# A ring of four split weight units and a later turn of the activations in a mixture-of-experts trunk

**Profiler page.** One profiled execution on the slowest core, in us unless ns is written; L12 is line 12 of the kernel. 1 busy time (PEld: TensorE's weight loads), 2 busy tenths in 40 slices (PEclk: granted clock), 3 DMA queues, 4 the chain that ended last, 5 costly groups with the idle time before them and its releaser, 6 DMA issues.

```text
span 1368.6 us, 17326 instructions
## 1 busy us (share of the span) xinstructions
PE 1323.0 (97%) x6404; PEld 1082.3 (79%) x6404; DVE 1155.5 (84%) x963; ACT 951.6 (70%) x879; POOL 72.3 (5%) x133
## 2 busy tenths in 40 slices
PE   8999999999999999999999999999999999999998
PEld 7776888888877887777777777777777777778887
DVE  6897655556889989999989999898999898899886
ACT  5676544446776777777777777777777777777775
POOL 2120920000200000000000000000000000000000
PEclk9999999999999999999999999999999999999999
DMA  8743765555299899999999999999999999999980
GB/s 302 265 133 92 252 204 193 184 185 166 81 363 335 306 341 359 366 390 394 379 388 354 346 381 382 392 381 391 357 359 362 385 393 389 336 395 368 354 311 31
DMA packets 197860, 422.46 MB, mean 309 GB/s; under 512 B 13064, under 2 KB 37392, under 8 KB 197776
## 3 DMA queue, kind: packets, MB, share of 16 engines
q1 hardware_dynamic: 197776, 421.35, 84.8%
HBM read 420.27 MB, written 1.05 MB: 308 GB/s over the span
## 4 chain that ended last, share of the span: by engine, by line
PE 76%; DVE 15%; ACT 5%; issue 2%; SPq 1%; DMA 1%; POOL 0%; ACTq 0%; DVEq 0%; POOLq 0%
PE ps L344 20%; PE ps L346 19%; PE ps L345 19%; DVE w_lo L324 11%; PE ps L952 5%; ACT w_hi L307 4%; PE ps L950 3%; PE ps L929 1%; PE ps L1092 1%; PE ps L932 1%; PE ps L1105 1%; PE ps L949 1%; PE ps L1111 1%; DMA raw<-in_attn_w_qkv_dram 1%; PE ps L1112 1%
## 5 line engine op out<-in xcount | busy, mean ns | idle before, releaser
L324 DVE TENSOR_TENSOR w_lo<-raw,w_hi 128x2048 fp32r<-128x2048 f32 x382 | 871.1, 2290 | 128.8 <-ACT w_hi L307 125.6
L307 ACT ACTIVATE w_hi<-raw 128x2048 fp32r<-128x2048 f32 x385 | 734.9, 1916 | 223.2 <-PE ps L346 203.6
L344 PE MATMUL ps<-w_hi,xe 128*128 128x512 f32 x392 | 156.3, 399 | 1.7 <-DVE w_lo L324 1.5
L346 PE MATMUL ps<-w_hi,xe 128*128 128x512 f32 x392 | 153.1, 391 | 0.0
L345 PE MATMUL ps<-w_lo,xe 128*128 128x512 f32 x392 | 152.8, 390 | 0.0
L344 PE MATMUL ps<-w_hi,h_t_hi 128*128 128x512 f32 x360 | 141.0, 392 | 2.2 <-DVE w_lo L324 2.2
L345 PE MATMUL ps<-w_lo,h_t_hi 128*128 128x512 f32 x360 | 140.2, 390 | 0.0
L346 PE MATMUL ps<-w_hi,h_t_lo 128*128 128x512 f32 x360 | 140.2, 389 | 0.0
L344 PE MATMUL ps<-w_hi,xb 128*128 128x512 f32 x336 | 135.2, 402 | 4.1 <-DVE w_lo L324 3.5
L346 PE MATMUL ps<-w_hi,xb 128*128 128x512 f32 x336 | 131.3, 391 | 0.0
L345 PE MATMUL ps<-w_lo,xb 128*128 128x512 f32 x336 | 131.0, 390 | 0.0
(11 more groups left out here) (321 smaller groups left out, 1890.4 us busy)
## 6 DMA issues: line engine op xcount, KB each, us to landing
raw<-in_moe_w_gate_dram SPq DMA_DIRECT2D x112, 1024.0 KB, 7.1
raw<-in_moe_w_up_dram SPq DMA_DIRECT2D x111, 1024.0 KB, 7.4
raw<-in_moe_w_down_dram SPq DMA_DIRECT2D x111, 1024.0 KB, 7.2
raw<-in_attn_w_qkv_dram SPq DMA_DIRECT2D x11, 1024.0 KB, 12.8
raw<-in_ffn_w_gate_dram SPq DMA_DIRECT2D x11, 1024.0 KB, 5.4
raw<-in_ffn_w_up_dram SPq DMA_DIRECT2D x11, 1024.0 KB, 5.4
raw<-in_ffn_w_down_dram SPq DMA_DIRECT2D x11, 1024.0 KB, 5.0
raw<-in_ple_w_gate_dram SPq DMA_DIRECT2D x8, 1024.0 KB, 5.3
```

The lines of the kernel that those rows point to most:

```text
L307: nc.scalar.activation(w_hi[:, u % SPLIT, :], raw_slot(u), ACT.Copy).then_inc(hi_ready, 1)
L324: nc.vector.tensor_tensor(w_lo[:, u % SPLIT, :], raw_slot(u), w_hi[:, u % SPLIT, :].bitcast(F32), ALU.subtract).then_inc(lo_ready, 1)
L344: nc.tensor.matmul(out, x[0], w[0], start=first, stop=False)
L346: return nc.tensor.matmul(out, x[1], w[0], start=False, stop=last)
```

**Starting point.**

| | before |
|---|---|
| time, median of three | 1371.45 us |
| profiled execution: time, span | 1370.36 us, 1368.6 us |
| TensorE matmuls (PE) | 1323.0 us, 97% |
| VectorE (DVE) | 1155.5 us, 84% |
| ScalarE (ACT) | 951.6 us, 70% |
| DMA, mean over the span | 309 GB/s |
| granted TensorE clock | 1.0 |
| chain that ended last | PE 76%, DVE 15%, ACT 5% |

**Reference program.**

```python
def swiglu(xn, w_gate, w_up, w_down):
    return (jax.nn.silu(xn @ w_gate) * (xn @ w_up)) @ w_down

def moe_swiglu(xn, w_router, w_gate, w_up, w_down):
    ...
    out = jnp.zeros_like(xn)
    for e in range(N_EXPERTS):
        ye = swiglu(xn, w_gate[e], w_up[e], w_down[e])
        out = out + gates[..., e:e + 1].astype(xn.dtype) * ye
    return out
```

**Patch.** From the first pair on, the ring of split units has four slots; the fourth is a new buffer, `w_more`, on the place of `extra_raw`, whose two extra raw slots are not needed any longer by then. To let the slot be `u % 4`, unit numbers of the pairs are raised by two experts' worth, and the counts waited for are lowered by as much (`rounds`); units of the tail are renumbered likewise (`U_TAIL`). ScalarE and VectorE split one unit further ahead (`AHEAD + 1`) in the pairs and in the last turn. TensorE turns the hidden activations of the block before behind the second gate unit, not the first, and ScalarE and VectorE take them up one unit later.

```diff
+U_PAIR = U_TURN - 2 + 2 * PER_EXPERT
+U_TAIL = U_PAIR + 2 + PER_EXPERT
+DEEP = SPLIT + 1
...
-        extra_raw = sb("extra_raw", [P, EXTRA * UNIT])
+        with nc.sbuf_tensor("extra_raw", [P, EXTRA * UNIT], F32) as extra_raw:
+            pass
+        w_more = sb("w_more", [P, 2, UNIT], F32R)
...
+        def rounds(u, k):
+            return PER_EXPERT * k - (2 * PER_EXPERT if u >= U_PAIR else 0)
+
+        def split_at(u):
+            if u >= U_PAIR:
+                at = u % DEEP
+                return (w_more[:, 0, :], w_more[:, 1, :]) if at == SPLIT else (w_hi[:, at, :], w_lo[:, at, :])
+            return w_hi[:, u % SPLIT, :], w_lo[:, u % SPLIT, :]
...
             if u >= SPLIT:
-                nc.scalar.wait_ge(unit_used, u - SPLIT + 1 + PER_EXPERT * k)
+                deep = u >= U_PAIR and not (isinstance(k, int) and k == 0 and u < U_PAIR + 2 + SPLIT)
+                nc.scalar.wait_ge(unit_used, u - (DEEP if deep else SPLIT) + 1 + rounds(u, k))
...
                             gate_or_up(u + 2 * n + half, n, half, x, g, k, few)
-                            if n == 0 and half == 0:
+                            if n == 0 and half == 1:
                                 if f == 0 and e == 0:
                                     pe.wait_ge(xe_lo_ready, 6 + 2 * k)
                                 transpose_hidden(g - 1, k, few=e == 1)
...
                     for n in range(4 if first and f == 0 and e == 0 else 6):
-                        split_hi(u + n + AHEAD, k)
+                        split_hi(u + n + AHEAD + 1, k)
...
-                        if n == 1:
-                            hidden_hi(g - 1, k, few=e == 1)
                         if n == 2:
+                            hidden_hi(g - 1, k, few=e == 1)
                             silus(g, u + 1, k)
...
-                        split_lo(u + n + AHEAD, k)
+                        split_lo(u + n + AHEAD + 1, k)
...
-                        if n == 1:
+                        if n == 2:
                             hidden_lo(g - 1, k, few=e == 1)
...
+            split_hi(U_PAIR + 2 + AHEAD)
             pair(0, first=True)
...
-            split_hi(U_TURN + AHEAD, turns)
...
-            split_lo(U_TURN + AHEAD, turns)
```

More of the change, by code:

```diff
@@ L72 @@
 EXTRA_TURNS = 10
-U_PAIR = U_TURN - 2
+U_PAIR = U_TURN - 2 + 2 * PER_EXPERT
+U_TAIL = U_PAIR + 2 + PER_EXPERT
+DEEP = SPLIT + 1
 def trunk(nc, dram):
@@ L278, in load_wait @@
             else:
-                eng.wait_ge(landed[ring(u) % RAW], 16 * (ring(u) // RAW + 1) + 16 * (PER_EXPERT // RAW) * k)
+                eng.wait_ge(landed[ring(u) % RAW], 16 * (ring(u) // RAW + 1) + 16 * (rounds(u, k) // RAW if isinstance(k, int) else PER_EXPERT // RAW * (k - 2)))
         def pick_of(e, tt):
@@ L295, in split_hi @@
             if u >= SPLIT:
-                nc.scalar.wait_ge(unit_used, u - SPLIT + 1 + PER_EXPERT * k)
+                deep = u >= U_PAIR and not (isinstance(k, int) and k == 0 and u < U_PAIR + 2 + SPLIT)
+                nc.scalar.wait_ge(unit_used, u - (DEEP if deep else SPLIT) + 1 + rounds(u, k))
+            hi = split_at(u)[0]
             if by is not None:
@@ L302, in split_hi @@
                     cols = slice(width * c, width * c + width)
-                    last = nc.scalar.activation(w_hi[:, u % SPLIT, cols], raw_slot(u)[:, cols], ACT.Copy,
+                    last = nc.scalar.activation(hi[:, cols], raw_slot(u)[:, cols], ACT.Copy,
                                                 scale=column(n, c0 + c))
@@ L306, in split_hi @@
                 return
-            nc.scalar.activation(w_hi[:, u % SPLIT, :], raw_slot(u), ACT.Copy).then_inc(hi_ready, 1)
+            nc.scalar.activation(hi, raw_slot(u), ACT.Copy).then_inc(hi_ready, 1)
         def split_lo(u, k=0, by=None):
-            nc.vector.wait_ge(hi_ready, u + 1 + PER_EXPERT * k)
+            nc.vector.wait_ge(hi_ready, u + 1 + rounds(u, k))
+            hi, lo = split_at(u)
             if by is not None:
@@ L317, in split_lo @@
                     cols = slice(width * c, width * c + width)
-                    last = nc.vector.scalar_tensor_tensor(out=w_lo[:, u % SPLIT, cols], in0=raw_slot(u)[:, cols],
+                    last = nc.vector.scalar_tensor_tensor(out=lo[:, cols], in0=raw_slot(u)[:, cols],
                                                           scalar=column(n, c0 + c),
-                                                          in1=w_hi[:, u % SPLIT, cols].bitcast(F32),
+                                                          in1=hi[:, cols].bitcast(F32),
                                                           op0=ALU.mult, op1=ALU.subtract)
@@ L323, in split_lo @@
                 return
-            nc.vector.tensor_tensor(w_lo[:, u % SPLIT, :], raw_slot(u), w_hi[:, u % SPLIT, :].bitcast(F32),
+            nc.vector.tensor_tensor(lo, raw_slot(u), hi.bitcast(F32),
                                     ALU.subtract).then_inc(lo_ready, 1)
         def split_wait(eng, u, k=0):
-            eng.wait_ge(lo_ready, u + 1 + PER_EXPERT * k)
+            eng.wait_ge(lo_ready, u + 1 + rounds(u, k))
         def load(eng, u, view, k=0):
@@ L338, in load @@
                 before_it = ring(u) - RAW
-                split_wait(eng, before_it if before_it < U_WIDE and u < U_PAIR else before_it + EXTRA, k)
+                before_it += EXTRA if before_it >= U_WIDE else 0
+                eng.wait_ge(lo_ready, before_it + 1 + rounds(u, k))
             eng.dma_start(dst, view).then_inc(landed[ring(u) % RAW], 16)
@@ L350, in weights @@
             at = c * width + n0
-            return w_hi[:, u % SPLIT, at:at + n], w_lo[:, u % SPLIT, at:at + n]
+            hi, lo = split_at(u)
+            return hi[:, at:at + n], lo[:, at:at + n]
         def acts(c, tt):
@@ L517, in _ @@
             for half, view in enumerate(down_views(e, FB - 1)):
-                load(sp, U_TURN + half, view, turns)
-            load_ple(1, U_TURN + 2, turns)
+                load(sp, U_TAIL + half, view, turns - 1)
+            load_ple(1, U_TAIL + 2, turns - 1)
             out = dram["out"][0].rearrange("(t p) d -> p t d", p=P)
@@ L1271, in _ @@
             for half in range(2):
-                down(U_TURN + half, FB - 1, half, JF + FB - 1, 1, turns, end=half == 1, h_t=(a_hi, a_lo))
+                down(U_TAIL + half, FB - 1, half, JF + 2 * FB - 1, 1, turns - 1, end=half == 1, h_t=(a_hi, a_lo))
             def last_scatter(n, tt):
@@ L1285, in next_part @@
             def next_part():
-                return project_part(1, *next(parts), U_TURN + 2)
-            unit(U_TURN + 2, turns)
+                return project_part(1, *next(parts), U_TAIL + 2)
+            unit(U_TAIL + 2, turns - 1)
             next_part()
@@ L1303, in _ @@
             last.then_inc(unit_used, 1)
-            gates(1, U_TURN + 3, turns)
+            gates(1, U_TAIL + 3, turns - 1)
         @block.scalar
@@ L1309, in used @@
             def used(u, k=0):
-                act.wait_ge(unit_used, u + 1 + PER_EXPERT * k)
+                act.wait_ge(unit_used, u + 1 + rounds(u, k))
             scratch = [tmp[:, 512:1024], tmp[:, 1024:1536], tmp[:, 1536:2048], xe[:, 0:512]]
@@ L1682, in pair @@
                             result_hi(u - 1, 0, k, free=not first)
-                        if n == 1:
+                        if n == 2:
                             hidden_hi(g - 1, k, few=e == 1)
-                        if n == 2:
                             silus(g, u + 1, k)
@@ L1736, in _ @@
                 else:
-                    used(U_TURN + 1, turns)
+                    used(U_TAIL + 1, turns - 1)
                 nc.scalar.activation(y_hi[:, 512 * n:512 * n + 512], ps[:, 3 + n, :], ACT.Copy).then_inc(y_hi_ready, 1)
-            split_hi(U_TURN + 1 + AHEAD, turns, by=(5, 0))
+            split_hi(U_TAIL + 1 + AHEAD, turns - 1, by=(5, 0))
             transposed_hi(5)
-            split_hi(U_TURN + 2 + AHEAD, turns, by=(5, 4))
+            split_hi(U_TAIL + 2 + AHEAD, turns - 1, by=(5, 4))
             square_norm(5, turns)
[L1744 to L1747, removed]
+            split_hi(U_TAIL + 3 + AHEAD, turns - 1, by=(5, 0))
+            split_hi(U_TAIL + 4 + AHEAD, turns - 1, by=(5, 4))
+            sigmoids(1, 0, U_TAIL + 4, turns - 1)
+            sigmoids(1, 1, U_TAIL + 6, turns - 1, tiles=(0,))
             act.wait_ge(resid_ready, 18)
             for h, bank in enumerate((GATE_BANKS[1][3], GATE_BANKS[1][0])):
-                used(U_TURN + 5 + h, turns)
+                used(U_TAIL + 5 + h, turns - 1)
                 nc.scalar.activation(sig[1][:, 256 * h:256 * h + 256], ps[:, bank, 0:256], ACT.Sigmoid,
@@ L1765, in used @@
             def used(u, k=0):
-                dve.wait_ge(unit_used, u + 1 + PER_EXPERT * k)
+                dve.wait_ge(unit_used, u + 1 + rounds(u, k))
             def norm_mean(n, tt):
@@ L2431, in _ @@
             pairs = dve.value_load(more[0:1, 1:2], min_val=0, max_val=EXTRA_TURNS // 2) + 3
```

(9 more changed lines are left out.)

**Predicted.** TensorE sets the pace, except for pauses at down units of 64-slot experts once per pair of blocks. About 32 us in reach less 9 us for remaining pauses and transfers gave 23 us: 1348 us, between 1337 and 1360 us.

**Outcome.** New time over old: 0.9742, so faster.

| | before | after |
|---|---|---|
| time, median | 1371.4 us | 1335.68 us (1335.17 to 1336.29, 4 runs) |
| ratio to before | | 0.9742, interval 0.9725 to 0.9759 |
| span of the profiled execution | 1368.6 us | 1333.4 us |
| TensorE matmuls / weight loads (PE / PEld) | 97% / 79% | 98% / 81% |
| VectorE, ScalarE | 84%, 70% | 86%, 71% |

A forecast was written before the change was run, and what follows sets the result against it.

The forecast's parts named there:

- about 32 us in reach: Over the stretch, two groups of matmuls: 23.4 us of TensorE idle time plus 4.5 and 3.6 us of longer matmuls.
- That the pauses come from the ring's depth and not from VectorE's speed: Down units of 64-slot experts: VectorE lacks places to work ahead, not throughput; a fourth place covers the pause.
- I take 9 us off for both: Pairs: 9 us deducted from the 32 us for pauses that stay at added-up results and for transfers, leaving 23 us.
- a pause that the forecast had expected there in kind: Two blocks per pair of experts that also add results: a few microseconds of pauses should stay.
- The average demand is nearer 387 GB/s: Pairs: a plain period without pauses asks for 411 GB/s, but slower periods with gathers lower the average to about 387.
- this lead of the raw ring: Pairs: the raw ring evens out in part the transfer demand of periods without pauses; no separate size given.
- The last turn has nothing to give: Last turn: TensorE is busy 123.39 us of 124, so no gain there.
- The way to the other side: Late activations in the last turn, and pauses returning as waits for raw weights: about 1376 us; chance of slower 0.05.
- Turning the activations a unit later costs nothing in the pairs: Pairs: down units use older activations, so the later turn costs nothing and moves no work.

**Why the forecast had the right cause and too small a gain.**

The forecast was 1348 us, 1337 to 1360; measured were 1335.7 us.

The step that failed was a size, "about 32 us in reach": the removed pauses were worth about 41 us. The table adds up the steps between the starts of the same 3572 matmuls in three traces, from 496 to 1306 us in the kernel before. Each step is put down to the matmul that it ends with. In the last column the down units load only half of their bytes, which frees the kernel after from the limit of the transfers.

| steps that end with, us | before | after | after, fewer bytes |
|---|---|---|---|
| down units of the 64-slot experts (336) | 108.3 | 76.2 | 76.2 |
| gate and up units of the 128-slot experts (1008) | 237.8 | 231.1 | 228.9 |
| adding up an expert's result (56) | 12.7 | 15.5 | 15.5 |
| all (3572) | 809.5 | 774.4 | 770.8 |

The forecast counted the first group with 20.0 us of idle time and 4.5 us of longer matmuls, 24.5 us; it gave 32.1 us. It counted the second with 7.0 us; it gave 6.7 us, or 8.9 us without the limit of the transfers. 32.1 and 8.9 are the 41.0 us.

The main cause is the fourth slot. Before the change a split slot was free again too late for the short units. In the kernel before, timeline at 903 to 909 us, ScalarE begins the high half for the first down unit when the last matmul of the second gate unit, at 903.60 us, is done; VectorE's low half follows, and TensorE, which needs 3.6 us for the two up units of eight matmuls, stands still:

```profile
903.60 0.39 PE L346 MATMUL ps<-w_hi,xe 128*128 128x512 f32 x1
904.09 1.92 ACT L307 ACTIVATE w_hi<-raw 128x2048 fp32r<-128x2048 f32 x1 [0.81 <-PE ps L346]
906.04 6.78 DVE L324 TENSOR_TENSOR w_lo<-raw,w_hi 128x2048 fp32r<-128x2048 f32 x3 [0.32 <-ACT w_hi L307]
```

From 903.60 us to 908.39 us, the first down matmul, are 4.79 us, where the matmul of the gate unit and the two up units are 17 steps of 0.23 us, 3.9 us. A fourth slot starts this chain one unit earlier. With four slots, the splits moved ahead, but the old turning place the kernel took 1338.9 us; with the later turning place and three slots 1372.9 us; with four slots, the later turning place, but the old order of the splits 1341.4 us; before it took 1371 us. So the slot is the main cause, with 29 us or more. Beside it the splits moved ahead add about 6 us, and the later turning place about 3 us, which the overlapping intervals leave unproven.

Point by point:

- That the pauses come from the ring's depth and not from VectorE's speed was right. Halving the loads of the down units in the kernel before changed neither time (1370.95 us) nor pauses, and a VectorE that was busy 29.27 us in a period of 32.42 us is busy 29.11 us in one of 31.16 us.
- "About 32 us in reach" was too small by 9 us and was the step that failed. I had added up TensorE's idle time and its longer matmuls. But a matmul's recorded 0.39 us runs past the start of the next, 0.23 us later, and covers the beginning of every pause. The pause recorded as 0.77 us is a step of 1.16 us instead of 0.23, a loss of 0.93 us, so that 0.16 us were missed in each of some 40 pauses of the down units. Steps between starts were the right measure. With them the removed pauses of both groups come to 41.0 us (table above). The Trainium skill, Perfetto Trace Analysis, section "Identifying the Most-Contended Engine", warns that the busy share of matmuls is a poor measure of how near TensorE is to its limit, and names the busy share of weight loads as a better one. The trace agrees: from a plain period before to one with the transfers relieved, matmuls go from 31.39 us of 32.42 us (97%) to 100%, weight loads from 25.09 us (77%) to 24.98 us of 30.04 us (83%), and the period gets 7% shorter.
- "I take 9 us off for both", pauses that VectorE leaves and transfers, was too much by about 3 us. TensorE waits 3.1 us for the low half of an expert's result in two blocks that add results, a pause that the forecast had expected there in kind; the steps grew by 2.8 us. It was there with the transfers relieved, and it was gone with the old order of the splits. The limit of the transfers cost 2.9 us by the medians (1335.7 us against 1332.8 us with the loads of the down units halved) and 3.6 us by the last line of the table (774.4 against 770.8). Together these are about 6 us, and 41 less 6 is the 35 us that the span fell.
- "The average demand is nearer 387 GB/s" was too low. In the 630.7 us that 20 periods took with the transfers relieved, their 240 units would have asked for 399 GB/s, above the flat 394 GB/s that the transfers reached. The kernel after took its units at 396 GB/s, so that the raw ring filled most of the gap. Landings went from 7.1 to 11.1 us. With six raw slots instead of seven the kernel took 1342.6 us, 7 us more, and its periods ask for 393 GB/s. The forecast had named this lead of the raw ring; it, and not a lower demand, kept the cost small.
- "The last turn has nothing to give" held: from its first matmul to the end were 151.3 us before and 151.2 us after. The way to the other side, activations turned late in the last turn, didn't occur.
- "Turning the activations a unit later costs nothing in the pairs" held but for two waits of 0.8 us in all. It seems to help: at the early place TensorE's turning waits for VectorE's product of gate and up, which now stands behind one more split (8.9 us of TensorE's waits in 14 places).

Both sizes erred in one direction. The range ended 1.3 us above the result: its lower end was 34 us of gain, hardly more than the 32 us in reach.

What stays open: how the 3 us between the two turning places divide, as the intervals of the two kernels overlap; what the limit of the transfers costs to the microsecond, as the medians give 2.9 us with overlapping intervals and single traces give more; and what the three parts are worth one by one beyond the pairs of edits that were run, as no run had the slot alone.

**What to carry to other kernels.**

Count what a removed pause is worth by the steps between the starts of matmuls, not by the idle time shown: here 32 us of rows stood for 41 us. Where units of uneven length share a ring, its depth has to cover the shortest run of units against the chain from a used slot to the next full one, and each engine's own order of work must run as far ahead as the ring does. Work out what the transfers must move once the pauses are gone, and compare it with the flat rate that they reach: here 399 against 394 GB/s, a gap small enough for the raw ring to bridge over three pairs. A further gain in TensorE's work would widen the gap; no run tried how much of it would turn into waits for transfers. And moving one kind of work ahead in an engine's order puts another kind back: here the wait for an expert's result cost 3 us.

**What the runs showed of the hardware.**

- The 16 engines move these 1 MB loads at 394 GB/s, flat over 630 us, with a DMA share of 1.04; 406 GB/s stood in a stretch of 4 us of the kernel before. In a table of the Trainium skill, DMA: Bandwidth & Descriptors, section "Measured (HBM→SBUF, 128 partitions, SWDGE, issued from GpSimd)", one load of 1 MB reaches 341 GB/s and one of 16 MB 425 GB/s; the stream here, issued by SyncE, lies between.
- At that limit a load's landing grew from 7.1 to 11.1 us (gate weights), and the engines that split the weights lost nothing: VectorE's low half took 2290 ns before and after, and 2289 ns with fewer bytes; ScalarE's high half 1916 and 1917 ns.
- In the kernel before, the first matmul after a pause takes 0.50 us in the records instead of 0.39 and holds the second back by 0.1 us (a step of 0.33 us instead of 0.23), which no idle time shows.
